# Prompt attention: the scaling of the probabilities divided between VectorE and POOL

**Trace summary.** One profiled execution on the slowest core, in us unless ns is written; L12 is line 12 of the kernel. 1 busy time (PEld: TensorE's weight loads), 2 busy tenths in 40 slices (PEclk: granted clock), 3 DMA queues, 4 the chain that ended last, 5 costly groups with the idle time before them and its releaser, 6 DMA issues. The chain is left out here.

```text
span 2980.4 us, 56567 instructions
## 1 busy us (share of the span) xinstructions
PE 2811.0 (94%) x25049; PEld 2529.0 (85%) x25049; DVE 1176.2 (39%) x1734; ACT 788.3 (26%) x1257; POOL 282.0 (9%) x288
## 2 busy tenths in 40 slices
PE   7999969998999899999998989999998889999997
PEld 7999966776899547999997739999995558999997
DVE  4333355176333342433343003333444443533335
ACT  3212212232222101222221023312225762322222
POOL 1000000001111200000002100000006860000000
PEclk9999989999999558999998999999999997999998
DMA  6222210110000001322226402222221010222222
GB/s 232 81 88 93 69 64 15 71 57 30 4 3 4 33 29 43 131 84 95 85 75 160 150 12 109 74 100 83 73 82 61 26 43 29 85 85 85 99 69 74
DMA packets 36805, 214.82 MB, mean 72 GB/s; under 512 B 5232, under 2 KB 5360, under 8 KB 20880
## 3 DMA queue, kind: packets, MB, share of 16 engines
q1 hardware_dynamic: 27936, 174.34, 17.0%
q0 software_dynamic: 8720, 38.28, 4.4%
HBM read 202.49 MB, written 12.17 MB: 72 GB/s over the span
## 5 line engine op out<-in xcount | busy, mean ns | idle before, releaser
L508 PE MATMUL banks<-xh,wh 128*128 128x272 f32 x3072 | 639.3, 289 | 30.8 <-DVE wl L1470 18.5
L508 PE MATMUL banks<-xh,wl 128*128 128x272 f32 x3072 | 638.1, 289 | 0.0
L508 PE MATMUL banks<-xl,wh 128*128 128x272 f32 x3072 | 635.5, 288 | 0.0
L508 PEld LDWEIGHTS banks<-xh,wh 128*128 128x128 f32 x3072 | 486.2, 189 | 31.6 <-DVE wl L1470 23.9
L508 PEld LDWEIGHTS banks<-xl,wh 128*128 128x128 f32 x3072 | 485.2, 189 | 0.0
L508 PEld LDWEIGHTS banks<-xh,wl 128*128 128x128 f32 x3072 | 481.7, 190 | 0.0
L1470 DVE TENSOR_TENSOR wl<-raw,wh 128x2048 fp32r<-128x2048 f32 (+2 forms) x160 | 323.9, 2024 | 109.7 <-ACT wh L1126 109.5
L1126 ACT ACTIVATE wh<-raw 128x2048 fp32r<-128x2048 f32 (+2 forms) x160 | 270.6, 1691 | 260.4 <-PE banks L508 243.9
L508 PE MATMUL banks<-hh,wl 128*128 128x272 f32 x1408 | 291.4, 288 | 0.0
L508 PE MATMUL banks<-hh,wh 128*128 128x272 f32 x1408 | 291.0, 288 | 0.0
L508 PE MATMUL banks<-hl,wh 128*128 128x272 f32 x1408 | 290.2, 288 | 0.0
(11 more groups left out here) (299 smaller groups left out, 2971.4 us busy)
## 6 DMA issues: line engine op xcount, KB each, us to landing
raw<-in_w_in SPq DMA_DIRECT2D x88, 1024.0 KB, 4.8
raw<-in_w_out SPq DMA_DIRECT2D x32, 768.0 KB, 4.2
raw<-in_w_out SPq DMA_DIRECT2D x32, 640.0 KB, 3.9
raw<-in_w_rk SPq DMA_DIRECT2D x8, 1024.0 KB, 4.8
arena<-in_pages_c POOLq DMA_DIRECT2D x32, 256.0 KB, 6.9
raw<-in_w_kv SPq DMA_DIRECT2D x6, 1024.0 KB, 5.1
raw<-in_w_v SPq DMA_DIRECT2D x4, 1024.0 KB, 4.8
raw<-in_w_o SPq DMA_DIRECT2D x4, 1024.0 KB, 4.8
```

The source lines that it names most:

```text
L508: ins = mm(pst[:, bank + half, 0:HALF], wt[:, s, w], a[:, half * HALF:(half + 1) * HALF], start=first, stop=last)
```

**Starting point.**

| | us |
|---|---|
| median of 3 runs (lowest to highest) | 2988.84 (2977.93 to 3018.4) |
| the profiled execution: its own time / its span | 2981.99 / 2980.4 |
| TensorE busy (share of the span) | 2811.0 (94%) |
| VectorE busy | 1176.2 (39%) |
| ScalarE busy | 788.3 (26%) |
| POOL busy | 282.0 (9%) |

**Reference program.**

```
p_c = softmax(q @ k_cmp.T - slope * d_c)     # 32 compressed blocks
p_s = softmax(q @ k_slc.T - slope * d_s)     # selected blocks: here all blocks up to the query
p_w = softmax(q @ k_win.T - slope * d_w)     # sliding window of 512
o   = g0 * p_c @ v_cmp + g1 * p_s @ v_slc + g2 * p_w @ v_win
```

**Change tried.** VectorE multiplies the probabilities of the selected keys, in `factors`, between the factors and the scaling of the compressed probabilities. POOL keeps those of the sliding keys. The semaphore `p_ready` becomes two, `slc_ready` and `win_ready`; TensorE's transposes wait for the one or both that they need.

```diff
             def turn_probs(S, p):
                 qt, n = S % 4, turns_to(S)
                 s = sbuf[(2 * S + p) % 6]
-                pe.wait_ge(p_ready, 2 * S + p + 1)
+                pe.wait_ge(slc_ready, 2 * S + p + 1)
+                if qt < 2:
+                    pe.wait_ge(win_ready, 2 * S + p + 1)
...
                 if qt < 2:
                     turn_group(n + p, slc + win)
                 else:
                     turn_group(n + 2 * p, slc)
+                    pe.wait_ge(win_ready, 2 * S + p + 1)
                     turn_group(n + 2 * p + 1, win)
...
                 dve.wait_ge(fac_ready, S + 1)
                 c = cmpb[:, x, :].rearrange("q (p c) -> q p c", p=2)
+                for p in range(2):
+                    w = sbuf[(2 * S + p) % 6][:, 0:P * (qt + 1)]
+                    dve.tensor_scalar(w, w, stats[:, x, 4, 3 * p + 1:3 * p + 2], None, ALU.mult).then_inc(slc_ready, 1)
                 dve.tensor_tensor(c, c, fac[:, :, 0:1].to_broadcast([P, 2, NCMP]), ALU.mult).then_inc(cmp_ready, 1)
...
                 for p in range(2):
                     s = sbuf[(2 * S + p) % 6]
-                    for n, c in ((1, slice(0, nk)), (2, slice(512, 512 + nk))):
-                        ins = pool.tensor_scalar(s[:, c], s[:, c], stats[:, x, 4, 3 * p + n:3 * p + n + 1], None,
-                                                 ALU.mult)
-                    ins.then_inc(p_ready, 1)
+                    pool.tensor_scalar(s[:, 512:512 + nk], s[:, 512:512 + nk], stats[:, x, 4, 3 * p + 2:3 * p + 3],
+                                       None, ALU.mult).then_inc(win_ready, 1)
```

More of the change, by code:

```diff
@@ L403, in program @@
         gates_s, fac_ready, cmp_ready, sample_ready = sem("gates_s"), sem("fac_ready"), sem("cmp_ready"), sem("sample_ready")
-        score_mm, score_taken, negmax, exp_done, p_ready = (
-            sem("score_mm"), sem("score_taken"), sem("negmax"), sem("exp_done"), sem("p_ready"))
+        score_mm, score_taken, negmax, exp_done, slc_ready, win_ready = (
+            sem("score_mm"), sem("score_taken"), sem("negmax"), sem("exp_done"), sem("slc_ready"), sem("win_ready"))
         turned, o_mm, o_taken = sem("turned"), sem("o_mm"), sem("o_taken")
```

**Outcome.** Slower: a run takes 0.64% more time than it did.

| | before | after |
|---|---|---|
| median of 20 runs each, us | 2988.07 | 3011.75 |
| lowest to highest, us | 2972.01 to 3018.4 | 2989.27 to 3043.33 |
| ratio after / before, 95% interval | | 1.0064 (1.0041 to 1.0087) |
| profiled execution: its own time / its span, us | 2981.99 / 2980.4 | 3012.36 / 3010.7 |
| POOL busy, us | 282.0 | 220.2 |

The kernel is slower by 0.64%, about 19 us, where a loss of 2 us was forecast. The ratio is estimated from the fast runs alone, so it is not the quotient of the two medians, which lie 24 us apart. Of the 30 us between the two profiled spans, 24 lie ahead of the stage, where no instruction differs; 8.1 us are the stage itself.

The account below looks back on a forecast made before the run. In the attention over the prompt TensorE, busy 88 to 90%, was taken as the bound, not POOL. 2988.8 us plus 7 for VectorE's delay less 5 for POOL's relief gave 2991 us, likely range 2972 to 3012.

Parts of the forecast that it names:

- POOL was not the bound, and its relief is worth at most 5 us: Attention over the prompt: of 12.6 us that TensorE's weight loads waited for POOL, 8 us in name only; gain at most 5.
- VectorE's scalings cost 0.73 to 0.97 us in each of eight groups: VectorE between one tile's factors and the next's maxima: two scalings of 384 columns delay the negation, which has no slack.
- The sum: Whole kernel: 2988.8 us plus 7 for VectorE's delay less 5 for POOL's relief, 2991 us; chance of within 2% 0.94.
- That delays exponentials, copies and transposes once in each group of four tiles: ScalarE and TensorE behind VectorE's negation: 6 to 8 us in all; the other three tiles have some slack.
- The rival: Each of VectorE's 64 new scalings waits out one of POOL's, 1.23 us: 79 us more, 3068 us; slower by over 2%: 0.04.

**Why the prediction missed the clock and held its range by luck.**

The forecast was 2991 us, a loss of 2 us that would not count; measured were 3011.75 us, slower by 0.64% (0.41 to 0.87%), 0.25 us below the top of the range of 2972 to 3012 us. That the range held is luck: it was drawn from the scatter of the runs of before, 2978 to 3018 us, and not from what made the kernel slower. The main cause is that VectorE's scalings, put ahead of the next tile's maxima, delay the negation that ScalarE's exponentials wait for. This lengthens a pause of TensorE from 0.76 to 1.70 us in six of the eight groups of four steps, and behind the longer pause TensorE's granted clock falls to its lower level, 1.2 GHz, for some 3 or 7 us: in four of the eight groups in one trace, in five in another.

- **POOL was not the bound, and its relief is worth at most 5 us.** Right in size, but part of the relief came by way of the clock, which was not foreseen. The waits of TensorE's weight loads for POOL, 12.6 us in all, are gone, but at the third tile the transposes still start when ScalarE has made its copy. With TensorE's pause filled by three matmuls that nothing uses, the first group of 32 matmuls for the values starts 1.8 us earlier in the stage than before the change (43.6 against 45.4 us), and the group of steps with POOL's small transfers takes 24.7 in place of 26.9 us. Together 4.0 us. They are not the shorter work of POOL alone: in the group with the transfers TensorE had waited 1.11 us for POOL before the change, and 2.0 of the 3.1 us by which the group was longer than the others came behind that pause, at the lower clock. In the opening of the stage the clock fell in both kernels, but at different places, so the 1.8 us are not POOL's alone either.
- **VectorE's scalings cost 0.73 to 0.97 us in each of eight groups, since the negation before the largest tile has no slack.** Right in mechanism and near in size: the period grew from 23.79 to 24.67 us with the pause filled, though the two scalings of 384 columns themselves took 1.08 us beside POOL's. Over the periods that the traces show it comes to 5 x 0.87 + 0.7 = 5.1 us; 6 to 8 us were forecast.
- **The sum, a loss of about 7 less a gain of 5.** Near for what it counted. With the pause filled the stage took 203.8 us against 203.4 us before, and the kernel 0.9993 of the time before (0.9955 to 1.0032).
- **The step that failed: "That delays exponentials, copies and transposes once in each group of four tiles: 8 x 0.73 to 0.97 is 6 to 8 us."** It counted the delay and put at nothing what TensorE's clock does when its pause grows. In the traces of the change the stage took 211.5 and 214.7 us, 8 and 11 us more than the 203.8 us with the pause filled. A fall stretches the values' 24 matmuls from 1.53 to as much as 2.83 us and the period from 24.7 to 26.3 or 27.3 us. The trace of before had shown the price: behind a pause of 1.90 us at 2267.72 us the 24 matmuls took 2.83 us. The four stretches of 20 us that were read ahead of the prediction, with TensorE busy for 87 to 90% and the clock at 1.00, lie outside the falls of that kernel, about 2269 to 2280 and 2364 to 2372 us.
- **The rival, scalings of VectorE and POOL that wait for each other, 3068 us.** It did not happen at that size. They do slow each other: the mean scaling of 512 columns on VectorE took 671 ns beside POOL's and 501 ns with POOL's cut to 8 columns. But with that collision removed the kernel was no faster (1.0051 of the time before, 1.0033 to 1.0069).

That the place is the cause was shown in both directions. With the same scalings moved behind the negation the kernel took 0.9979 of the time before (0.9948 to 1.001), and the pause was 0.58 us. On the kernel before, some 0.7 us of unused reciprocals at that place gave 1.0055 (1.0029 to 1.0081) without any new division of the work. Nor is the number of columns what counts: with VectorE's scalings cut to 8 columns the kernel still took 1.0037 (1.0012 to 1.0062), since a small delay is enough for the pause, 1.48 us, and the clock. That the pause brings the clock down was shown by filling it: the delay stayed, and the loss was gone (0.9993).

The granted clock of the timed runs says the same. The share of the span that it was short of full speed, span x (1 - mean granted clock), comes in the mean to 172 and 174 us in two series of the kernel before (31 and 18 runs), 185 and 179 us in two series of the change, 189 us with the delay alone, 166 us with the pause filled and 162 us with the scalings behind the negation.

On the clock the Trainium skill, in "TensorE: Matmul & The Clock Gate", section "A second HAM failure mode: psum-queue depth-cycling", tells of a kernel whose TensorE idles briefly and often between groups of matmuls, so that the clock swings between its two levels and the bursts lose throughput. This case's trace agrees: 1.00 ahead of a pause of 1.70 us, 0.51 from 2422.9 to 2426.2 us behind it, with both lengths of the group, 1.53 and 2.83 us, in one stage. On the collision the Trainium skill's "SBUF — State Buffer", section "SBUF: two separate sides", has VectorE and POOL share one pair of ports under an exclusive lock that is held for a whole instruction, where VectorE's operation is in a mode that uses two ports or has two inputs in SBUF. The trace shows a slowing, 0.92 us for the second scaling of 512 columns of a step whose first took 0.49 us. But POOL's scaling is on record from 2420.89 to 2422.75 us, beside most of the first and all of the second, and the second ended at 2422.15 us: by these rows it did not wait out POOL's whole instruction, and the measured times decide here.

What stays open. The pause of 1.70 us is there in groups in which the clock does not fall, too (2396.15 us: pause 1.70 us, then 24 matmuls in 1.53 us); what decides between them was not tried. And the two traces of the change show 8 and 11 us in the stage where the timed runs show 12 to 26 us and, a second time, 10 to 26 us. The clock of those runs does not say where in the span it was low, so whether their stages hold more falls was not seen. The 24 us by which the first trace of the change began the stage later are chance: the second began it at 2231.1 us, the kernel before at 2235.7 us.

**What to carry to other kernels.**

Work that moves to an engine with time to spare belongs behind the operation that another engine waits for: here the same scalings cost 19 us ahead of the negation and nothing that can be measured behind it. In a stage in which TensorE is handed work in short pieces, ask of every added delay whether it lengthens TensorE's longest pause, and look at the granted clock of the matmuls that follow, over the whole stage and not in a few stretches of it. A pause filled with matmuls that nothing uses tells the delay from the clock, and can by itself give the time back.

**What was unexpected of the hardware.**

- A pause 0.9 us longer, once in a period of about 25 us, was followed by the lower clock: behind pauses of 0.30 to 0.76 us at this place the clock stayed up, behind pauses of 1.38 to 1.71 us it fell in 21 of 30 groups in five traces. In the trace of the change a pause of 1.14 us had no fall behind it; before the change one of 1.11 us, at POOL's small transfers, had one.
- A short operation beside a large one of POOL can take longer than a larger one alone: with VectorE's scalings cut to 8 columns its product of 64 columns took 0.53 us while POOL was scaling, where a scaling of 384 columns took 0.43 us with POOL's cut short. In the change, behind VectorE's long scalings, the same product took 0.21 us, also while POOL was scaling; what decides was not tried.
- The same code reached the stage at 2231.1 us in one execution and at 2259.8 us in another: a difference of two spans says little until it is taken stage by stage.
